# Norm weights spread by TensorE, one weight split on GpSimd, and tile three's squares earlier

## What was changed

The norm weights now come as one row, `g_row`, ahead of the first tile. TensorE multiplies that row by a constant row of 1/512 (`ln_mean`), which puts it into every partition of two PSUM banks, and VectorE copies it out times 512. The eight filler matmuls ahead of the first transpose become three before the spread and two behind it. The low part of panel 0 is computed by GpSimd. ScalarE's high copy of tile 0 and VectorE's low part of tile 0 move from round 1 to round 2 of their loops, behind the third tile's squares and multiplication.

```diff
@@ sync
+            sp.dma_start(g_row[:], I["g_mix"]).then_inc(s_const, 16)
             for t in range(TILES):
...
                 sp.dma_start(xs[0:n, t % XS, :], src).then_inc(s_x[t % XS], 16)
-                if t == 0:
-                    sp.dma_start(g_mix_b[:], I["g_mix"][0].partition_broadcast(P)).then_inc(s_const, 16)
@@ gpsimd
+            pool.memset(ln_mean[:], 1.0 / D_CONV).then_inc(s_ident, 1)
             pool.memset(eps_rms[:], RMS_EPS).then_inc(s_eps, 1)
...
             for c in range(16):
-                pool.memset(inv_cnt[:, c:c + 1], 1.0 / (c + 1))
-            pool.memset(ln_mean[:], 1.0 / D_CONV).then_inc(s_ident, 1)
+                op = pool.memset(inv_cnt[:, c:c + 1], 1.0 / (c + 1))
+            op.then_inc(s_ident, 1)
+            pool.wait_ge(s_whi, 1)
+            pool.tensor_tensor(w_lo[0][:], w_raw[0][:], w_hi[0][:].bitcast(F32), ALU.subtract).then_inc(s_wlo, 1)
@@ scalar
-                if t >= 1 and t != 3:
+                if t >= 2 and t != 3:
+                    if t == 2:
+                        h_hi_copy(0)
                     h_hi_copy(t - 1)
                 if t in (2, 3, 4):
                     split_hi(t - 2)
@@ vector
-            dve.wait_ge(s_const, 16)
+            dve.wait_ge(s_const, 17)
+            for h in range(2):
+                op = dve.tensor_scalar(g_mix_b[:, h * 512:(h + 1) * 512], ps[:, 4 + h, :], float(D_CONV), None, ALU.mult)
+            op.then_inc(s_const, 1)
+            dve.wait_ge(s_const, 18)
             for t in range(TILES):
...
-                if t >= 1 and t != 3:
+                if t >= 2 and t != 3:
+                    if t == 2:
+                        h_lo_split(0)
                     h_lo_split(t - 1)
-                if t in (2, 3, 4):
+                if t in (3, 4):
+                    dve.wait_ge(s_wlo, 1)
                     split_lo(t - 2)
                 if t == 2:
                     h_lo_split(2)
@@ tensor
             pe.wait_ge(s_ident, 1)
-            keep_running(7, 8)
+            keep_running(7, 3)
+            pe.wait_ge(s_ident, 2)
+            pe.wait_ge(s_const, 16)
+            for h in range(2):
+                op = pe.matmul(ps[:, 4 + h, :], ln_mean[0:1, :], g_row[:, h * 512:(h + 1) * 512], start=True, stop=True)
+            op.then_inc(s_const, 1)
+            keep_running(7, 2)
             turn(0)
             keep_running(7, 1)
             turn(1)
```

More of the change, by code:

```diff
@@ L107, in build @@
         squares = at("squares", [P, D], F32, r_s)
+        g_row = at("g_row", [1, D], F32, r_s + 4096)
         first_root = at("first_root", [P, 1], F32, r_s + 2 * D * 4)
@@ L853, in _ @@
                 if t == 6:
-                    act.wait_ge(s_ident, 2)
+                    act.wait_ge(s_ident, 3)
                     grow(V, 0, 0, 0, HIST, ACT.Copy)
@@ L1192, in _ @@
             dve.wait_ge(s_histT, 1)
-            dve.wait_ge(s_ident, 3)
+            dve.wait_ge(s_ident, 4)
             dve.tensor_copy(U[:, :, PH + SEQ:PH + SEQ + PH],
```

## The program it belongs to

```python
def rmsnorm(x, g):
    xf = x.astype(jnp.float32)
    y = xf * lax.rsqrt(jnp.mean(xf * xf, axis=-1, keepdims=True) + RMS_EPS)
    return (y * g.astype(jnp.float32)).astype(x.dtype)

def layer(x, pool_hist, conv_hist, past, p):
    h = rmsnorm(x, p['g_mix'])
    z = h @ p['w_in']          # 1024 x 3584, split into pool, GLU and gate columns
    ...
    x = x + merged @ p['w_out']
    x = x + hier_moe(rmsnorm(x, p['g_ffn']), ...)
    return x, new_pool, new_conv
```

## Where the time went without the edit

| | before |
|---|---|
| time, median of 3 runs | 936.5 us (936.16 to 936.84) |
| profiled execution, its time | 937.19 us |
| profiled execution, its span | 935.4 us |
| TensorE matmul busy | 916.6 us, 98% of the span |
| VectorE busy | 697.5 us, 75% |
| ScalarE busy | 444.2 us, 47% |
| GpSimd busy | 84.5 us, 9% |
| share of the chain of waits: PE, DVE, DMA | 90%, 5%, 2% |

### Profiler output for the unedited kernel

The page is one execution under the profiler, slowest core; times in us unless marked ns, Lnnn a source line. Parts: engine busy times, 40 slices in busy tenths (PEclk is TensorE's granted clock), DMA queues, the critical chain, the costliest instruction groups (busy, mean ns, idle before and its releaser), DMA issues.

```text
span 935.4 us, 13521 instructions
## 1 busy us (share of the span) xinstructions
PE 916.6 (98%) x5006; PEld 812.7 (87%) x5006; DVE 697.5 (75%) x956; ACT 444.2 (47%) x705; POOL 84.5 (9%) x110
## 2 busy tenths in 40 slices
PE   8999999999999999999999999999999999999995
PEld 6999999999999999999988888777777878787862
DVE  5648797777887877537731338799898989898977
ACT  6612211221111128932400334478778787878755
POOL 0000000010000000000000002321212122222110
PEclk9999999999999999999999999999999999999999
DMA  9020111111111310112511675599999999999978
GB/s 302 15 68 23 46 46 46 40 37 46 52 39 45 91 45 26 34 34 90 165 57 44 219 261 184 209 331 370 356 380 363 387 368 377 375 381 371 365 240 348
DMA packets 75147, 170.14 MB, mean 182 GB/s; under 512 B 11067, under 2 KB 48459, under 8 KB 62801
## 3 DMA queue, kind: packets, MB, share of 16 engines
q1 hardware_dynamic: 65873, 152.05, 45.9%
q0 software_dynamic: 9216, 17.32, 5.8%
HBM read 156.83 MB, written 22.47 MB: 192 GB/s over the span
## 4 chain that ended last, share of the span: by engine, by line
PE 90%; DVE 5%; DMA 2%; issue 2%; ACT 1%; SPq 0%; POOLq 0%; DVEq 0%; ACTq 0%
PE ps L1773 44%; PE ps L2056 16%; PE ps L1961 10%; PE ps L2033 9%; PE ps L2049 3%; PE ps L2010 2%; PE ps L1915 1%; PE ps L2018 1%; DVE x L1735 1%; DMA xs<-in_x_prompt 1%; DVE hT L1147 1%; PE ps L1796 1%; PE ps L1851 1%; PE ps L1902 1%; DMA yy<-YK 1%
## 5 line engine op out<-in xcount | busy, mean ns | idle before, releaser
L1773 PE MATMUL ps<-hT,w_hi 128*128 128x352 f32 x1344 | 328.6, 326 | 0.8 <-DVE hT L1147 0.8
L1773 PEld LDWEIGHTS ps<-hT,w_hi 128*128 128x128 f32 x1344 | 235.1, 188 | 1.9 <-DVE hT L1147 1.2
L1773 PE MATMUL ps<-hT,w_lo 128*128 128x352 f32 x672 | 218.0, 324 | 0.0
L1221 DVE SCALAR_TENSOR_TENSOR C<-V,w_dw,C 128x1086 f32<-128x1086 f32 x120 | 154.8, 1344 | 0.3
L1597 DVE TENSOR_TENSOR wgu_lo<-wgu,wgu_hi 128x1024 fp32r<-128x1024 f32 (+1 forms) x128 | 133.7, 1086 | 1.5 <-ACT wgu_hi L1032 1.3
L1773 PEld LDWEIGHTS ps<-hT,w_lo 128*128 128x128 f32 x672 | 125.9, 187 | 0.0
L1032 ACT ACTIVATE wgu_hi<-wgu 128x1024 fp32r<-128x1024 f32 x124 | 114.5, 955 | 8.4 <-PE ps L2056 4.8
L2056 PE MATMUL ps<-wgu_hi,XT_hi 128*128 128x512 f32 x224 | 100.0, 447 | 0.0
L1631 DVE TENSOR_TENSOR wdn_lo<-wdn,wdn_hi 128x1024 fp32r<-128x1024 f32 x62 | 73.2, 1222 | 26.9 <-ACT wdn_hi L1071 26.9
L1961 PE MATMUL ps<-wo_hi,hT 128*128 128x512 f32 x288 | 91.6, 399 | 0.0
L2056 PE MATMUL ps<-wgu_lo,XT_hi 128*128 128x512 f32 x224 | 88.2, 394 | 0.0
(11 more groups left out here) (286 smaller groups left out, 1489.3 us busy)
## 6 DMA issues: line engine op xcount, KB each, us to landing
wgu<-in_w_gate SPq DMA_DIRECT2D x32, 1024.0 KB, 15.0
wgu<-in_w_up SPq DMA_DIRECT2D x32, 1024.0 KB, 18.3
wdn<-in_w_down SPq DMA_DIRECT2D x32, 1024.0 KB, 18.3
w_raw<-in_w_in SPq DMA_DIRECT2D x28, 512.0 KB, 3.9
yy<-YK SPq DMA_DIRECT2D x16, 512.0 KB, 8.2
xs<-in_x_prompt SPq DMA_DIRECT2D x8, 512.0 KB, 7.4
wo_raw<-in_w_out SPq DMA_DIRECT2D x8, 512.0 KB, 5.1
xr<-in_x_prompt SPq DMA_DIRECT2D x16, 256.0 KB, 2.7
```

What stands on the lines that cost most here:

```text
L1221: op = dve.scalar_tensor_tensor(out=C[:, g, :], in0=V[:, g, k:k + CWID], scalar=w_dw[:, g, k:k + 1], in1=C[:, g, :], op0=ALU.mult, op1=ALU ...
L1773: op = pe.matmul(ps[:, bank_of(m, c), 0:CH], a[s][:, k, :], r[:, k, c * CH:(c + 1) * CH], start=(k == 0 and q == 0), stop=(k == K - 1 and ...
```

## Forecast, written ahead of the run

TensorE was taken to bound the kernel, on 90% of the chain of waits. Gains and losses before the first product cancelled, moving its start from 17.24 to 17.4 us (+0.2 us): 936.7 us, range 935.6 to 938.3 us.

## Timing with the edit

About level: a run takes 0.33% more time than it did.

| | before | after |
|---|---|---|
| time, median of 7 runs each | 936.72 us (936.16 to 937.51) | 939.91 us (938.86 to 940.74) |
| ratio after / before | | 1.0033, 95% interval 1.0022 to 1.0045 |
| profiled execution: time, span | 937.19, 935.4 us | 940.74, 938.9 us |
| start of the first product in it | 17.24 us | 20.45 us |

A forecast was written before the change was run, and what follows sets the result against it.

The forecast's parts named there:

- what the change is worth is the start of the first product: Lead-in before TensorE's first product: the change gains only what it moves that start, 17.24 us before; everything behind shifts alike.
- the sum of the moves: Lead-in up to the first product: gains and losses cancel, start at 17.4 instead of 17.24 us, +0.2 us.
- VectorE's split and its pauses: VectorE ahead of the first product: its 1.21 us split of the first weight panel and its norm-multiplication pauses are removed.
- the pauses: VectorE, between its three norm multiplications: removed, since tile three's squares no longer queue behind a copy; no separate size.
- the third transposition now queues behind fillers: TensorE before the first product: with ScalarE copying only after its panel split, the last split ends near 17.3 us.
- the spread, 3.1 us expected: TensorE after six filler records: four double-width records at the early rate, 3.1 us, ending at 7.0 us.
- The first reciprocal: VectorE, after copying 1024 columns out of PSUM: moves from 6.62 to about 8.4 us, 1.8 us late.
- The named other way: First product, 4.18 us: TensorE still at its early rate, costing 2.5 us, 939.0 us in all; no separate chance.
- A slower kernel: Whole kernel: slower outcome given chance 0.10, against 0.85 for within 0.2% and 0.05 for faster by over 0.2%.
- GpSimd's split: GpSimd, first weight panel's 1024 columns: about 2.7 us, started near 14.7 us and ending at 17.4 us.

## Afterwards

### Why the prediction was wrong: behind the one-row matmuls TensorE was still at its lower level

The prediction was 936.7 us with no real change, in 935.6 to 938.3 us; measured were 939.91 us against 936.72, 3.2 us or 0.33% slower. The main cause: the two one-row matmuls that spread the norm weights kept TensorE at its lower level through the first two of the three transpositions, until 15.78 instead of 6.58 us, so that the first product started at 20.45 instead of 17.24 us. With the same spread on all 128 rows TensorE rose at 6.55 us and the product started at 17.37 us, which puts 3.08 of the 3.21 us on the rows. That is from one profiled execution each, and the changed kernel's was the slowest of its seven; in a second one, the fastest of five, the product started at 19.70 us, which makes it 2.33 us. By medians the kernel with the full-row spread was 0.86 us over the kernel before, in place of 3.19, which leaves 2.3 us for the rows as well.

- **Right: what the change is worth is the start of the first product.** Across the seven profiled executions, time minus that start lies between 918.5 and 920.3 us (937.19 − 17.24 before, 940.74 − 20.45 after), while the start itself runs from 16.67 to 20.45 us. What follows moves along, but for up to 1.8 us behind it: in the four executions with 919.5 us or more, the kernel before among them, the granted clock is 0.50 for 6.83 us around 585 us; in the other three it is so for 3.41 us or not at all.
- **Right: the sum of the moves, had the clock been as before.** It came to a start at 17.4 us; with the full-row spread it was 17.37. The first norm multiplication was late by about as much as VectorE's split and its pauses gave back. One reason in it was wrong, though: the pauses were to go because the third tile's squares no longer queue behind a copy. The one pause that counted, 1.43 us ahead of the second multiplication, was a wait for the second tile's rows: with the spread by DMA back and the squares still moved, 1.34 us of it stood there again. The term came out right all the same, since the change drops that spread too: the rows land sooner and the first multiplication comes later, and which of the two is enough was not tested.
- **Wrong, and it decides: "the third transposition now queues behind fillers", priced at the faster rate.** The three transpositions with the four fillers between them took from 11.13 to 17.97 us, 6.84 us, with the one-row spread and from 10.21 to 14.88 us, 4.67 us, with the full-row one. That is 2.17 of the 3.08 us. The prediction gave no reason why the rate should have risen by then: before, TensorE rose during its sixteen full-row filler records, which ended at 7.76 us; now only six of them came before the one-row matmuls, and it was still low at 15 us.
- **Mis-sized: the spread, 3.1 us expected, 3.72 measured.** The 0.386 us a record in the kernel before was a mean over slow and fast ones; the first six took 2.93 us, 0.488 each. The first reciprocal came at 9.59 instead of the forecast 8.4 us. With full rows, the spread ended 0.9 us earlier, which is the rest of the 3.08 us.
- **The named other way was near, but in the wrong place.** It let TensorE run slowly in the first product, for 2.5 us more and 939.0 us in all. That product took its usual 4.16 us; the slow stretch lay ahead of it. A slower kernel, for whatever reason, had a chance of 0.10, and what would have raised it was in view: warm-up matmuls were being swapped for another kind of work.
- **Not the cause: GpSimd's split and the moved squares.** With the spread alone undone the product started at 16.67 us and the kernel took 935.90 us beside 936.19, a difference the interval (0.9985 to 1.0004) doesn't separate from none. GpSimd's split took 2.36 us where 2.7 was estimated and VectorE's takes 1.22 (median). The Trainium skill's "GPSIMD Engine Reference" (3.1, Elementwise) has GpSimd 1.96 times slower than VectorE in adding two float32 tensors; this trace agrees for the subtraction, with 1.94.

The Trainium skill's "TensorE: Matmul & The Clock Gate" (Part 1) says that the default state is throttled and that activity releases it. The first half agrees with the trace (full-row weight loads of 333 ns at first, 190 ns later). The second is not the whole of it here: the changed kernel's TensorE was busy without a break from 1.60 to 10.24 us and stayed low. The run with the same columns on 128 rows, whose first transposition took 1.09 instead of 1.97 us, shows that the rows matter as well.

What stays open: how much of the delay is owed to the idling of 0.9 us before the first transposition. One filler more behind the one-row matmuls closed that gap and took 2.1 us off the median, but the rise differs by 1.5 us between two executions of the changed kernel itself.

### What to carry to other kernels

Before replacing warm-up matmuls by useful ones, look at how many rows of the array those use: a one-row matmul costs its columns and, here, left TensorE at its lower level. Padding the row to 128 rows with zeros kept the columns and gave back 2.3 us by medians, though even so the kernel was no faster than the one before (937.05 beside 936.19 us). In a short serial lead-in, price each TensorE step at both levels and ask which work is to bring the faster one.

### What the runs showed of the hardware that was not expected

- One-row matmuls left TensorE low: with 1024 columns of full-row fillers replaced by 1024 one-row columns, the kernel otherwise as before, the first transposition's loads were still slow at 10 us, and the product started at 18.74 instead of 17.24 us. With 128 rows in the spread, 127 of them zeros, TensorE rose at 6.55 us, as early as in the kernel before.
- The profile gives a granted clock of 1.00 for stretches in which a weight load takes 333 instead of 190 ns: these traces have no clock record before the first rise. Where the first record begins (4.81 to 15.78 us in the seven traces) is the time of the rise.
- Once risen, the level outlived 2 us without a matmul (full-row spread: idle from 8.2 to 10.21 us, then eight loads in 0.85 us).
- When TensorE rises differs between executions of one kernel, 14.3 against 15.8 us in two of the changed kernel. Of the 2.57 us between these two (938.17 and 940.74 us), 0.75 lie in the start of the first product and the rest behind it, where the slower one has the granted clock at 0.50 for 6.83 us from 582 us on and the faster one not.
